# Layer 1 of a hybrid decoder step: the prompt's two score maxima earlier among the rounds of the key choice, with columns of their own

**Profile.** How to read it: one execution, slowest core, us unless ns; L and a number is a source line. 1 busy time by engine, 2 the same in 40 slices (tenths; PEclk the granted TensorE clock), 3 DMA queues, 4 the chain that set the end, 5 groups by cost and what they waited for, 6 DMA issues and landing times.

```text
span 1671.9 us, 21512 instructions
## 1 busy us (share of the span) xinstructions
PE 1562.1 (93%) x7946; PEld 1218.4 (73%) x7946; DVE 1200.0 (72%) x1530; ACT 828.2 (50%) x840; POOL 168.8 (10%) x258
## 2 busy tenths in 40 slices
PE   5999899699999899768989999999999999999997
PEld 4665545599999656534678888788888888888885
DVE  1997634544444369964478898888978888788886
ACT  2013420333332231553266776767667676776764
POOL 3001301000000023775200000000000000000000
PEclk9999999799999999989989999999999999999999
DMA  9340314555551433543549999999999999999994
GB/s 296 113 141 20 101 63 151 177 180 174 177 177 58 152 105 106 153 103 85 191 166 329 397 354 322 341 316 382 330 322 362 316 388 318 326 361 322 384 312 163
DMA packets 170900, 385.81 MB, mean 231 GB/s; under 512 B 29590, under 2 KB 74775, under 8 KB 170666
## 3 DMA queue, kind: packets, MB, share of 16 engines
q1 hardware_dynamic: 162434, 367.00, 62.6%
q0 software_dynamic: 8368, 17.47, 4.0%
HBM read 377.55 MB, written 7.19 MB: 230 GB/s over the span
## 4 chain that ended last, share of the span: by engine, by line
PE 81%; DVE 12%; ACT 3%; DMA 2%; issue 1%; SPq 0%; POOL 0%; DVEq 0%; ACTq 0%
PE psum L1445 77%; DVE zone L2827 2%; DVE zone L2825 2%; DMA arena<-e_w_in 2%; ACT arena L986 1%; PE psum L2199 1%; DVE parts L3014 1%; DVE arena L3058 1%; DVE zone L2712 0%; PE psum L1658 0%; ACT parts L1371 0%; ACT zone L982 0%; DVE parts L3000 0%; DVE zone L2711 0%; PE psum L2061 0%
## 5 line engine op out<-in xcount | busy, mean ns | idle before, releaser
L1445 PE MATMUL psum<-parts 128*128 128x512 f32 (+3 forms) x5100 | 1039.7, 365 | 24.8 <-DVE parts L2616 8.1
L1445 PEld LDWEIGHTS psum<-parts 128*128 128x128 f32 (+1 forms) x5100 | 870.4, 188 | 182.8 <-issue 17.3
L3014 DVE TENSOR_TENSOR parts<-arena,parts 128x2048 fp32r<-128x2048 f32 (+1 forms) x280 | 604.0, 2168 | 107.9 <-ACT parts L1371 106.9
L1371 ACT ACTIVATE parts<-arena 128x2048 fp32r<-128x2048 f32 (+1 forms) x280 | 509.7, 1822 | 219.7 <-PE psum L1445 205.8
L1445 PE MATMUL psum<-arena 128*128 128x320 f32 (+13 forms) x1312 | 282.0, 404 | 18.6 <-DVE zone L2806 10.0
L1445 PEld LDWEIGHTS psum<-arena 128*128 128x128 f32 (+3 forms) x1312 | 182.9, 178 | 112.7 <-issue 49.3
L1445 PE MATMUL psum<-arena,zone 128*128 128x512 f32 (+7 forms) x438 | 110.8, 506 | 5.9 <-ACT arena L986 2.8
L1160 ACT ACTIVATE parts<-arena 128x1024 fp32r<-128x1024 f32 x66 | 67.4, 1057 | 98.8 <-PE psum L1445 98.8
L2616 DVE TENSOR_TENSOR parts<-arena,parts 128x1024 fp32r<-128x1024 f32 x66 | 78.6, 1223 | 22.2 <-ACT parts L1160 22.2
L986 ACT ACTIVATE arena<-psum 128x512 f32<-128x512 f32 (+6 forms) x106 | 57.3, 590 | 75.1 <-PE psum L2061 20.9
L1445 PEld LDWEIGHTS psum<-arena,zone 128*128 128x128 f32 (+4 forms) x438 | 48.7, 160 | 55.5 <-issue 48.2
(11 more groups left out here) (397 smaller groups left out, 890.9 us busy)
## 6 DMA issues: line engine op xcount, KB each, us to landing
arena<-o_we_down SPq DMA_DIRECT2D x88, 1024.0 KB, 5.9
arena<-o_we_gate SPq DMA_DIRECT2D x64, 1024.0 KB, 6.7
arena<-o_we_up SPq DMA_DIRECT2D x64, 1024.0 KB, 6.1
arena<-o_we_gate SPq DMA_DIRECT2D x32, 768.0 KB, 4.4
arena<-o_we_up SPq DMA_DIRECT2D x32, 768.0 KB, 4.3
arena<-e_w_in SPq DMA_DIRECT2D x7, 2048.0 KB, 20.4
arena<-e_w_gate SPq DMA_DIRECT2D x11, 1024.0 KB, 5.5
arena<-e_w_up SPq DMA_DIRECT2D x11, 1024.0 KB, 8.0
```

Of the source, the lines that this page charges most:

```text
L1371: act.activation(hi_piece(i, words), raw_piece(i, words), ACT.Copy).then_inc(behind("piece_hi"), 1)
L1445: return pe.matmul(dst, w, m, start=start, stop=stop)
L3014: dve.tensor_tensor(lo_piece(i, words), raw_piece(i, words), hi_piece(i, words).bitcast(F32), ALU.subtract).then_inc(behind("piece_lo"), 1)
```

**Old kernel.**

| | us |
|---|---|
| median of 3 runs | 1670.73 (1669.99 to 1670.84) |
| the profiled execution's own time | 1673.67 |
| its span | 1671.9 |
| PE busy in the span | 1562.1 (93%) |
| DVE busy | 1200.0 (72%) |
| ACT busy | 828.2 (50%) |
| share of PE in the chain that ended last | 81% |
| share of DVE in it | 12% |

**Computes.**

```python
sc = indexer_scores(qib, wib, ki)                 # who may be attended
_, idx = lax.top_k(sc, topk)                      # prompt: 64 of 256, sample: 256 of 2056
s = einsum('btgrd,btkgd->btgrk', qg, k_sel) * HEAD_DIM ** -0.5
s = where(valid, s, NEG)
pr = softmax(s, axis=-1)
o = einsum('btgrk,btkgd->btgrd', pr, v_sel)
x = x + concat([att, short_conv], -1) @ o_w_out   # then moe_swiglu
```

**Modification.** Three edits go together.

The two calls of `prompt_max` stand behind rounds 19 and 21 of the key choice instead of 21 and 26, `prompt_probs(0)` right behind the second, `prompt_probs(1)` behind round 26 instead of 28. `gated_inputs` moves from behind round 18 to behind 17, `pack_queries` stays behind 20. The negated maxima, sums and reciprocals of the two tiles get eight columns each instead of sharing eight, so that `prompt_max(1)` may run before `exp_prompt(0)` is done with tile 0's. The wait of `prompt_probs(1)` for `share_prompt(0)` is gone for the same reason.

```diff
-        mx, nmx, sums, rsum = new(8), new(8), new(8), new(8)
+        mx, nmx, sums, rsum = new(8), new(16), new(16), new(16)
+        nmx_p, sums_p, rsum_p = [[t[:, 8 * i:8 * i + 8] for i in range(2)] for t in (nmx, sums, rsum)]
...
-                    ins = act.activation(probs_p[i][:, h, :], probs_p[i][:, h, :], ACT.Exp, bias=nmx[:, h:h + 1],
-                                         scale=HD ** -0.5, accum_out=sums[:, h:h + 1])
+                    ins = act.activation(probs_p[i][:, h, :], probs_p[i][:, h, :], ACT.Exp, bias=nmx_p[i][:, h:h + 1],
+                                         scale=HD ** -0.5, accum_out=sums_p[i][:, h:h + 1])
...
-                dve.tensor_scalar(nmx, mx, -HD ** -0.5, None, ALU.mult).then_inc(sem("nmx_p_ready"), 1)
+                dve.tensor_scalar(nmx_p[i], mx, -HD ** -0.5, None, ALU.mult).then_inc(sem("nmx_p_ready"), 1)
...
                 dve.wait_ge(sem("exp_p_ready"), i + 1)
-                if i:
-                    dve.wait_ge(sem("probs_p_ready"), 1)
-                dve.reciprocal(rsum, sums).then_inc(sem("rsum_p_ready"), 1)
+                dve.reciprocal(rsum_p[i], sums_p[i]).then_inc(sem("rsum_p_ready"), 1)
...
-            choose_halves({8: qk_sums, 12: qk_rotate, 18: gated_inputs, 20: pack_queries, 21: lambda: prompt_max(0),
-                           24: lambda: prompt_probs(0), 26: lambda: prompt_max(1), 28: lambda: prompt_probs(1)})
+            def prompt_next():
+
+                prompt_max(1)
+                prompt_probs(0)
+
+            choose_halves({8: qk_sums, 12: qk_rotate, 17: gated_inputs, 19: lambda: prompt_max(0), 20: pack_queries,
+                           21: prompt_next, 26: lambda: prompt_probs(1)})
```

More of the change, by code:

```diff
@@ L1281, in share_prompt @@
                 for h in range(8):
-                    ins = act.activation(probs_p[i][:, h, :], probs_p[i][:, h, :], ACT.Copy, scale=rsum[:, h:h + 1])
+                    ins = act.activation(probs_p[i][:, h, :], probs_p[i][:, h, :], ACT.Copy, scale=rsum_p[i][:, h:h + 1])
                 ins.then_inc(sem("probs_p_ready"), 1)
```

**Outcome.**

| | before | changed |
|---|---|---|
| median (12 runs each, same chip) | 1670.53 us (1668.61 to 1674.26) | 1665.86 us (1663.05 to 1667.78) |
| the profiled execution | 1673.67 | 1665.47 |
| its span | 1671.9 | 1663.8 |
| PE busy in it | 1562.1 | 1566.7 |

What follows compares the result with a forecast made beforehand. PE bounds the kernel, standing 10.04 us for tile 1's maximum. Of 10.0 us gained upstream, late value pages leave 5.8 at `weigh_pair(3)`: 1670.73 - 5.8 = 1664.9 us, range 1661.5 to 1668.5.

Steps and rivals of the forecast that it cites:

- Order of DVE: Key choice on DVE: prompt maxima start at 690.30 and 699.80 without waiting, margins 0.6 and 1.0 us.
- `scores(2)`: On PE after the turned keys: starts at 706.8 instead of 717.53, takes 3.7 us at full clock instead of 6.09.
- So ACT, not DVE, sets the end here: 10.0 us earlier: ACT's chain through `exp_prompt(1)` and the copies ends at 716.8 instead of 726.74.
- PE arrives at `weigh_pair(3)` at 808.8: PE and ACT carry the 10.0 us lead on to `weigh_pair(3)`, before at 818.79.
- hidden by the wait for the pages, up to 4 us: Sign of being wrong: a clock fall between 710 and 730 slows `scores(3)`, covered by PE's page wait.
- What is late next: At `weigh_pair(3)`: POOL's value pages go out only 2.3 us earlier, so it starts at 813.0, gaining 5.8 us.
- Now it is on the path: Last value page, issued at 806.7, lands 6.2 us later at 812.9, and `weigh_pair(3)` waits for it.
- The rule and the row: Pages beside SP's weights: the turn-taking rule gives nearly 2.2 us landing, the trace row more; forecast took 6.2.
- the clock falls in PE's wait: Rival, 17%: clock falls in PE's 4 us page wait, the burst behind loses 2.43; gain 3.4 us, 1667.3.
- The forecast's own course: Main case, 52%: pages land 4 to 8 us after issue, clock full in PE's 4 us wait; 1663 to 1667.
- The slower rival: Rival, 8%: pages land behind the whole weights queue, at 820.8 or later; 1675.1 us.

Runs made afterwards that it cites:

- e1_columns: The changed kernel with DVE's order of before, leaving only the separate columns and the removed wait; 1670.44 us, 0.9997 of before.
- e2_first_only: The changed kernel with tile 1's maximum back behind round 26 and the reciprocals behind 24 and 28; 1671.11 us, 1.0001 of before.
- e3_fill_after: The changed kernel with 60 matmuls whose results nobody reads added in PE's waits for ACT; 1667.01 us, 0.9978 of before.
- second profile of the changed kernel: The changed kernel itself, unaltered, measured again on the chip of a later group; 1663.73 us, 0.9958 of before.
- e7_fill_late_weights: `e3_fill_after` with SP's first piece of experts' weights issued behind `weigh_pair(3)` instead of `weigh_pair(2)`; 1662.67 us, 0.9952 of before.
- e6_short_pool: The changed kernel with eight new-value loads and two convolution-tail stores issued by SP instead of POOL; 1664.56 us, 0.9966 of before.

**Why the prediction came out right, and where it didn't.**

**Order of DVE: right.** Both maxima stand at the forecast time and wait for nothing, with margins of 0.6 and 1.1 us (685.29 + 1.16 against 687.08; 693.48 + 2.00 against 696.58). Tile 1's negated maximum is there by 702.6, 1.1 later than forecast, since L2809 took 1.4 us in this profile; ACT only asks for it at 707.35. `e1_columns` and `e2_first_only` confirm that the columns and the removed wait are worth nothing and that the gain needs tile 1's place.

**`scores(2)`: right but for 0.8 us.** It started at 19.1 relative where 706.8 means 18.3, and took 3.65 us at full clock. The 0.8 is the first fall of the clock: 24 transposes took 4.80 us behind a wait of 3.19.

**"So ACT, not DVE, sets the end here: 10.0 us earlier" and "PE arrives at `weigh_pair(3)` at 808.8": the step that failed.** The term was mis-sized: 10.0 forecast, 4.8 and 7.3 in the two profiles. The wait that the change took away had been one stop of 10 us; what is left are shorter stops for ACT, of 0.7 to 5.1 us, and I let all of PE's work between them run at full clock, because the earlier trace rows had one wait of 2.97 us behind which nothing was slow. The same trace spoke against it: behind 3.40 us of waiting, the 24 transposes at 732.30 had run at half clock. I had named a fall between 710 and 730 as something that would be "hidden by the wait for the pages, up to 4 us". It came, it came again at 734 and 748, and together the falls used up the whole cover. With PE kept busy in `e3_fill_after` the lead is 10.2 us, of which 7.4 are the order and the rest what the clock had cost before.

Where the first profile lost its 5.4 us against `e3_fill_after` can be followed along PE's path. The transposes of `turn_keys(1)` (4.80 us) put `scores(2)` 1.0 later, those of `turn_keys(0)` (4.93) cost 1.1 more. Tile 1's values (3.26 against 1.98), `scores(1)` (4.04 against 3.60) and the mask (2.04 against 1.15) cost 1.28, 0.44 and 0.89 in full, or nearly. Of the 2.30 of the weighing (5.95 against 3.65) only 0.9 stayed, since PE otherwise waits there for DVE. The 0.88 of tile 0's values cost nothing: in `e3_fill_after` ACT waits at this place for the convolution and for tile 1's reciprocal instead.

**What is late next: half right.** The bound set by the pages held wherever it could be seen: POOL's first page 2.0 us earlier (2.3 forecast), `weigh_pair(3)` released at 124.3 relative in `e3_fill_after` and 125.0 in the second profile of the changed kernel, against 813.0 - 688.5 = 124.5 forecast. The slowest of the last pages took 4.7, 5.8 and 6.4 us from issue in the three profiles, against 6.2. But in the first profile PE came after the last page, so there the step "Now it is on the path" doesn't hold. The net gain still fits: 4.7 and 6.6 us by the medians of the two measurements, against 5.8. That is in part luck. The forecast's own course, pages last and the clock full, was seen in neither profile of the changed kernel. Two limits happen to lie within a microsecond or two of each other: pages allow 5.3 to 5.9, the clock 4.8 to 7.3.

**The rule and the row.** The forecast went by the earlier trace rows and not by the rule. `e7_fill_late_weights` against `e3_fill_after` decides for the row: 2.1 against 5.2 us in the median for the last 12 or 13 pages. The Trainium skill (DMA: Bandwidth & Descriptors, Queues, rings and completion order) has each engine take turns between the queues by packets. The prediction worked out from it a landing near the lower bound; no run here shows pages beside several queued pieces landing that fast throughout.

**The rival "the clock falls in PE's wait"** describes the second profile: there PE waits for a page, the burst behind it is slow, and 3.6 us are left, where the rival had 3.4. The forecast's own case had the clock full in the page wait. Behind the page waits of 2.07 and 4.28 us the burst took 5.38 and 5.02 us instead of 3.71, a loss of 1.7 and 1.3 where the rival had 2.4. The larger loss was one that neither had: the waits for ACT ahead of it. The slower rival needed a landing of 9.7 us; none over 6.4 was seen among the last pages.

**Open:** why the clock falls behind a wait of 2 to 3 us in one execution and not in the next. Nothing was tried on that. Open too is why L2809 took 1.42 us for 8 columns where it took 0.34 before; it cost PE nothing here. And the spread of the changed kernel's runs (1663.05 to 1667.78) is as wide as the gain.

**What to carry to other kernels.**

When one long stop of PE is removed, price the short stops that remain at either clock level, and don't call a possible fall hidden before all such falls on the way have been added up against the cover. Before moving PE's work earlier, look at what a transfer's issuer has ahead of it and at what is queued beside the transfer: here, once the clock was held up, moving ten small DMAs off POOL's list or the weights behind the last use of the pages was each worth over 4 us. Two limits that lie close should be removed together; either alone (`e3_fill_after`, `e6_short_pool`) measured no better than the change, both together gave 0.9946 and 0.9952.

**What the runs showed of the hardware.**

- The granted clock fell behind waits of 2.94 and 2.96 us in two executions (`scores_prompt(1)` in 3.54 and 3.49 us) and not behind one of 2.97 in a third (2.00).
- 60 matmuls of 128x128 whose results nobody reads, put into PE's waits, went with a clock of 1.00 from 694 to 762 and a path of PE 5.4 us shorter than in the first profile of the changed kernel, though PE had more to do. In the kernel before, such matmuls made the path 2.9 us shorter.
- Of the last pages of 64 KB issued by POOL, from 795 on, the median landed in 2.1 us with none of SP's pieces of 1024 KB queued, and in 5.2 with six queued from 800.09 on. The slowest took 2.5 and 5.8, and 6.4 in another run.
